# Entry to attention of a two-layer diffusion step: stores behind the loads, one low part on VectorE, key rows marked in a gap, rotary weights as one 64-column stationary

### What does this kernel compute?

```python
# layer 0: gated short convolution, then a squared-ReLU MLP
# layer 1: latent attention, then a squared-ReLU MLP
h = rmsnorm(x, norm1_g) * (1 + sc1) + sh1
q = rmsnorm(rmsnorm(h @ w_dq, q_norm_g) @ w_uq, qn_g)        # 384 -> 16 heads x 96
ckv, kpe = split(h @ w_dkv, [256, ])                          # kpe: 32 rotary columns, one for all heads
ckv = rmsnorm(ckv, kv_norm_g)
kn, v = split(ckv @ w_ukv, 64 + 64 per head)
k = rmsnorm(concat(kn, kpe), kn_g)                            # the norm of a head's key takes kpe in
q, k = rope_tail(q), rope_tail(k)                             # 2-D rotary on the last 32 of 96
o = block_attention(q, concat(k, k_cache), concat(v, v_cache)) @ w_o
# outputs: y_prompt, y_sample, new_ckv, new_kpe
```

### Which lines change?

- **Stores.** SyncE issues the load of block 7 ahead of the wait for the normalized ckv and the store of new_ckv, the loads of blocks 8 to 15 next, and only then waits for the rotary keys and stores new_kpe.
- **One low part.** The low part of block 8 (384 words) goes from GpSimd to VectorE, where it stands between `expand` of pair 0 and `key_inverse(0)`. The high part of block 7 (768 words) on ScalarE goes from the end of `queries(1)` to a place behind the third of the five pieces of `expand` of pair 0.
- **Key rows.** `mark_keys(0)` goes from its place ahead of `rotate_queries(1)` to a place between the low parts of blocks 1 and 2, behind waits for the sums product and for the block of hidden values.
- **Rotary weights.** High and low part of the 32 columns are written side by side, as 64 columns for each of the eight feature blocks. One matmul with 64 stationary columns makes high·high and low·high in separate rows, a second with the 32 high columns adds high·low: 4 matmuls for a feature block where there were 6. `kturn` becomes a matmul of 64 rows with `kpe_fold`, two 32 x 32 identities on top of each other, which adds the two row groups while it turns them. GpSimd makes `kpe_fold` at the start.

```diff
-    return "vector" if b < FIRST_INS or B_DQ < b < B_UQ or odd_late else "pool"
+    return "vector" if b < FIRST_INS or B_DQ < b < B_UQ or b == UQ_BLOCKS[3][1] or odd_late else "pool"
...
+        def kpe_words(part):
+            return hl_of(B_KPE)[:, 0, 0:KT * 2 * ROPE].rearrange("p (k n) -> p k n", k=KT)[:, :, part * ROPE:(part + 1) * ROPE]
+        def kpe_raw():
+            return raw_of(B_KPE)[0][:, :].rearrange("p (k n) -> p k n", k=KT)[:, :, P - ROPE:P]
...
+            b = B_UQ + RINGS[1][2] + RINGS[1][1]
+            load(b)
             sp.wait_ge(t_done, T_OWN)
             sp.dma_start(new_ckv, ckv[:, :, 0:NP]).then_inc(ckv_stored, 16)
+            for b in range(b + 1, B_WO):
+                load(b)
             freed(sp, ("kturn", 1))
             sp.dma_start(new_kpe, kpe[:, 0, :]).then_inc(kpe_stored, 16)
-            for b in range(B_UQ + RINGS[1][2] + RINGS[1][1], B_MLP1):
+            for b in range(B_WO, B_MLP1):
                 load(b)
...
+            pool.wait_ge(const_in, 16)
+            pool.tensor_tensor(kpe_fold[:, :], ident[0:2 * ROPE, 0:ROPE], ident[0:2 * ROPE, ROPE:2 * ROPE],
+                               ALU.add).then_inc(fold_set, 1)
...
-            for b in range(B_LAT + ahead, B_UQ + RINGS[1][2]):
+            for b in range(B_LAT + ahead, B_UQ + 2):
                 if lo_engine(b) == "pool":
                     split_lo(pool, b)
+            full(pool, ("mean", 3))
+            lo_ready(pool, B_UQ + 1)
+            pool.wait_ge(hidden_in, 16)
+            mark_keys(0)
+            for b in range(B_UQ + 2, B_UQ + RINGS[1][2]):
+                split_lo(pool, b)
...
             b = split_next(1)
-            lo_ready(pool, b - 1)
-            pool.wait_ge(hidden_in, 16)
-            mark_keys(0)
             rotate_queries(1)
...
-            act.activation(tmp[4][:, :], full(act, ("kpe",)), ACT.Copy).then_inc(free_of(("kpe",)), 1)
+            act.activation(tmp[4][0:2 * ROPE, :], full(act, ("kpe",))[0:2 * ROPE, :], ACT.Copy).then_inc(free_of(("kpe",)), 1)
...
-                if c + 1 < UQ_CHUNKS:
+                if c + 1 < UQ_CHUNKS and c != 1:
                     split_hi(UQ_BLOCKS[c][1] + RINGS[1][2])
...
             for i in range(5):
                 expand(0, i)
+                if i == 2:
+                    split_hi(UQ_BLOCKS[1][1] + RINGS[1][2])
...
-                ins = wide(kpe_out, kpe_w, tile_cols(k), h, k, k == 0, k == KT - 1)
+                both, high = slice(k * 2 * ROPE, (k + 1) * 2 * ROPE), slice(k * 2 * ROPE, k * 2 * ROPE + ROPE)
+                for z in range(2):
+                    pe.matmul(kpe_out[0:2 * ROPE, half(z)], kpe_w[:, 0, both], h[:, 0, k, half(z)],
+                              start=k == 0, stop=False, skip_group_check=True)
+                for z in range(2):
+                    ins = pe.matmul(kpe_out[0:ROPE, half(z)], kpe_w[:, 0, high], h[:, 1, k, half(z)],
+                                    start=False, stop=k == KT - 1, skip_group_check=True)
...
-                    ins = pe.transpose(out[:, tile_cols(t)], tmp[4][:, tile_cols(4 * i + t)], ident[:, :])
+                    ins = pe.matmul(out[:, t * ROPE:(t + 1) * ROPE], tmp[4][0:2 * ROPE, tile_cols(4 * i + t)], kpe_fold[:, :],
+                                    start=True, stop=True)
...
-                    got = full(dve, name).rearrange("p (t n) -> p t n", n=P)[:, :, P - ROPE:P]
+                    got = full(dve, name)[:, 0:4 * ROPE].rearrange("p (t n) -> p t n", n=ROPE)
...
             for i in range(5):
                 expand(0, i)
+            split_lo(dve, UQ_BLOCKS[3][1])
             key_inverse(0)
```

More of the change, by code:

```diff
@@ L303, in build @@
         kpe_sq = new("kpe_sq", [P, KTILES])
+        kpe_fold = new("kpe_fold", [2 * ROPE, ROPE])
         g_col = new("g_col", [P, 1])
@@ L431, in build @@
          tok_ready, kpe_ready, kT_hi_done, max_done, p_hi_done, p_lo_done, o_scaled, o_hi_done, o_lo_done,
-         up_out, up_relu, y_stored, ckv_stored, kpe_stored, gcol_set, columns_set, rot_set) = (sem(n) for n in (
+         up_out, up_relu, y_stored, ckv_stored, kpe_stored, gcol_set, columns_set, rot_set,
+         fold_set) = (sem(n) for n in (
             "half_full half_added value_low_out sums_out vec_loaded const_in edges_in tables_in "
@@ L438, in build @@
             "p_hi_done p_lo_done o_scaled o_hi_done o_lo_done up_out up_relu y_stored ckv_stored kpe_stored "
-            "gcol_set columns_set rot_set").split())
+            "gcol_set columns_set rot_set fold_set").split())
         def unit_ps(name):
@@ L485, in split_lo @@
             eng.wait_ge(w_hi_done, b + 1)
+            if b == B_KPE:
+                eng.tensor_tensor(kpe_words(1), kpe_raw(), kpe_words(0).bitcast(F32),
+                                  ALU.subtract).then_inc(w_lo_done[lo_engine(b)], 1)
+                return
             eng.tensor_tensor(hl_of(b)[:, 1, 0:words], raw_of(b)[0][:, 0:words], hl_of(b)[:, 0, 0:words].bitcast(F32),
@@ L602, in _, with mark_keys @@
             pool.tensor_copy(x_own[:, :, :], x[:, :, 0:OWN]).then_inc(own_copied, 1)
-            for b in range(B_LAT + ahead, B_UQ + RINGS[1][2]):
+            def mark_keys(s):
+                after(pool.memset(kT[s][QK:QROWS, 0, 0:N].bitcast(F32), 0.0))
+                after(pool.tensor_copy(kT[s][QK:QROWS, 0, N:KEYS], hidden[QK:QROWS, :]))
+                pool.memset(kT[s][QK:QK + 1, 0, :].bitcast(F32), 1.0).then_inc(rows_set, 1)
+                pool.wait_ge(rows_set, s + (2 if s else 1))
+            for b in range(B_LAT + ahead, B_UQ + 2):
                 if lo_engine(b) == "pool":
                     split_lo(pool, b)
+            full(pool, ("mean", 3))
[4 more added lines that the diff above has]
+                split_lo(pool, b)
             def scale_keys(p):
@@ L638, in rotate_queries @@
                     pool.wait_ge(q_rotated, 1)
[L640 to L645, removed]
             full(pool, ("kpe",))
@@ L657, in split_next @@
                 for k in range(b, b + n):
-                    split_lo(pool, k)
+                    if lo_engine(k) == "pool":
+                        split_lo(pool, k)
                 return b + n
@@ L665, in _ @@
             pool.memset(qT[QK:QROWS, 0, :].bitcast(F32), 1.0).then_inc(rows_set, 1)
-            pool.wait_ge(rows_set, 1)
+            pool.wait_ge(rows_set, 2)
             b = split_next(3)
@@ L716, in split_hi @@
                     full(act, LAST_UNIT[hl_before(b)])
-                act.activation(hl_of(b)[:, 0, 0:words], tile[:, 0:words], ACT.Copy).then_inc(w_hi_done, 1)
+                if b == B_KPE:
+                    act.activation(kpe_words(0), kpe_raw(), ACT.Copy).then_inc(w_hi_done, 1)
+                else:
+                    act.activation(hl_of(b)[:, 0, 0:words], tile[:, 0:words], ACT.Copy).then_inc(w_hi_done, 1)
             def square(src, width, cols=slice(0, N)):
@@ L1261, in kturn @@
                 freed(pe, ("kpe",))
+                pe.wait_ge(fold_set, 1)
                 out = fill(name)
                 for t in range(4):
-                    ins = pe.transpose(out[:, tile_cols(t)], tmp[4][:, tile_cols(4 * i + t)], ident[:, :])
+                    ins = pe.matmul(out[:, t * ROPE:(t + 1) * ROPE], tmp[4][0:2 * ROPE, tile_cols(4 * i + t)], kpe_fold[:, :],
+                                    start=True, stop=True)
                 filled(ins, name)
```

### What does the profiler show before the change?

One profiled execution on the slowest core, in us unless ns is written; L12 is line 12 of the kernel. 1 busy time (PEld: TensorE's weight loads), 2 busy tenths in 40 slices (PEclk: granted clock), 3 DMA queues, 4 the chain that ended last, 5 costly groups with the idle time before them and its releaser, 6 DMA issues.

```text
span 1534.1 us, 19100 instructions; the slowest of 8 cores (1526.1 to 1534.1 us)
## 1 busy us (share of the span) xinstructions
PE 1478.2 (96%) x7755; PEld 1271.5 (83%) x7755; DVE 878.3 (57%) x1112; ACT 514.2 (34%) x817; POOL 500.7 (33%) x277
## 2 busy tenths in 40 slices
PE   5899999999999999999999999999998999998998
PEld 4688888888788888888888888888778899898898
DVE  6874335575752534435252443526757777768887
ACT  4211111321430312112121212122346688855554
POOL 0032223122122222222212121212218645635886
PEclk8999999999999999999999999999999999999999
DMA  9442232143031231313132231313212100016775
GB/s 290 157 124 109 83 110 83 69 139 122 14 124 69 83 110 56 123 41 124 42 104 88 83 110 56 123 42 101 63 55 63 49 16 29 29 45 217 244 241 164
DMA packets 45418, 153.09 MB, mean 100 GB/s; under 512 B 5522, under 2 KB 8084, under 8 KB 45332
## 3 DMA queue, kind: packets, MB, share of 16 engines
q1 hardware_dynamic: 45332, 151.88, 29.8%
HBM read 151.10 MB, written 0.75 MB: 99 GB/s over the span
## 4 chain that ended last, share of the span: by engine, by line
PE 81%; DVE 10%; ACT 3%; issue 3%; DMA 2%; POOL 1%; SPq 1%; DVEq 0%; ACTq 0%; POOLq 0%
PE ps L1069 68%; PE ps L1347 3%; DVE up_sq L1976 3%; PE ps L1277 3%; PE ps L1076 2%; PE ps L1366 1%; DVE w_hl L486 1%; DMA shift_rows<-in_mod_rows_dram 1%; PE ps L1325 1%; DMA w_raw<-in_wall_dram 1%; PE ps L1077 1%; PE ps L1300 1%; ACT w_hl L717 1%; POOL w_hl L486 1%; DVE up_sum L1971 1%
## 5 line engine op out<-in xcount | busy, mean ns | idle before, releaser
L1069 PE MATMUL ps<-h,w_hl 128*128 128x512 f32 x3168 | 732.9, 393 | 14.8 <-DVE h L1583 5.0
L1069 PEld LDWEIGHTS ps<-h,w_hl 128*128 128x128 f32 x3168 | 597.2, 189 | 144.3 <-DVE h L1522 9.0
L486 POOL TENSOR_TENSOR w_hl<-w_raw,w_hl 128x1024 fp32r<-128x1024 f32 (+3 forms) x149 | 375.1, 2522 | 952.5 <-ACT w_hl L717 952.3
L1069 PE MATMUL ps<-hid,w_hl 128*128 128x512 f32 x1536 | 350.1, 390 | 0.0
L1069 PEld LDWEIGHTS ps<-hid,w_hl 128*128 128x128 f32 x1536 | 288.3, 188 | 59.6
L717 ACT ACTIVATE w_hl<-w_raw 128x1024 fp32r<-128x1024 f32 (+3 forms) x188 | 189.8, 1019 | 432.8 <-PE ps L1069 310.3
L1474 DVE CUSTOM_DVE_ANT_0 mod_raw<-mod_raw,cond_row 128x1024 f32<-128x1024 f32 x80 | 176.9, 2212 | 67.9 <-ACT tmp L784 66.3
L1545 DVE SCALAR_TENSOR_TENSOR x<-ps,mod,x 128x1024 f32<-128x1024 f32 (+1 forms) x77 | 93.5, 1214 | 186.8 <-PE ps L1069 186.0
L1687 DVE SCALAR_TENSOR_TENSOR tmp<-ps,tmp 128x1024 f32<-128x1024 f32 x32 | 39.2, 1225 | 165.5 <-ACT tmp L824 165.5
L824 ACT ACTIVATE tmp<-ps 128x1024 f32<-128x1024 f32 x32 | 32.9, 1028 | 210.2 <-PE ps L1069 210.2
L1076 PE MATMUL ps<-h_own,w_hl 128*128 128x296 f32 x256 | 66.1, 348 | 6.8 <-POOL w_hl L486 3.9
(11 more groups left out here) (189 smaller groups left out, 1506.2 us busy)
## 6 DMA issues: line engine op xcount, KB each, us to landing
w_raw<-in_wall_dram SPq DMA_DIRECT2D x172, 512.0 KB, 4.6
mod_raw<-in_mod_rows_dram SPq DMA_DIRECT2D x80, 512.0 KB, 4.6
x<-in_x_t_dram SPq DMA_DIRECT2D x8, 512.0 KB, 10.5
scale_rows<-in_mod_rows_dram SPq DMA_DIRECT2D x8, 512.0 KB, 19.4
shift_rows<-in_mod_rows_dram SPq DMA_DIRECT2D x8, 512.0 KB, 19.2
w_raw<-in_wall_dram SPq DMA_DIRECT2D x8, 256.0 KB, 2.6
w_raw<-in_wall_dram SPq DMA_DIRECT2D x4, 384.0 KB, 4.9
mod_raw<-in_wall_dram SPq DMA_DIRECT2D x2, 512.0 KB, 19.6
```

What stands on the lines that cost most here:

```text
L486: eng.tensor_tensor(hl_of(b)[:, 1, 0:words], raw_of(b)[0][:, 0:words], hl_of(b)[:, 0, 0:words].bitcast(F32), ALU.subtract).then_inc(w_lo_d ...
L1069: ins = pe.matmul(out[:, half(z)], w[:, a, cols], src[:, b, k, half(z)], start=first and n == 0, stop=last and n == 2)
```

### How long did it take before?

| | us |
|---|---|
| median of 3 runs | 1540.7 |
| lowest and highest | 1540.05 and 1647.62 |
| the profiled execution's own time | 1535.93 |
| its span, slowest core (core 4) | 1534.1 |
| spans of the eight cores | 1526.1 to 1534.1 |
| TensorE busy | 1478.2 |
| VectorE, ScalarE, GpSimd busy | 878.3, 514.2, 500.7 |

### Faster or slower?

Run time stayed within half a per cent, down by 0.45%.

The changed kernel takes 1534.5 us in the median against 1540.6 of the kernel before in the same set; the ratio is 0.9955 with an interval of 0.9943 to 0.9968, so 4.9 to 8.8 us less. A second set, on the chip of the last experiments, gave 1538.55 against 1543.45, ratio 0.9967 [0.9955, 0.9979]. A gain of 5 to 7 us was measured where 3.7 was forecast: 1534.5 for 1537.0. It lies in the stated range, but by its size it is the case of rival (a) (5.5 to 6 less, 1535) and not that of the forecast (2 to 5 less). By 2% it is "the same".

The account below looks back on a forecast made before the run. TensorE, 81% of the chain, bounds the kernel. Core 1: -0.47 - 3.66 + 0.24 + 0.9 - 0.45 = -3.44; the slowest core 3.7 less, so the median 1540.7 becomes 1537.0 us, range 1530.5 to 1542.5.

Parts of the forecast that it names:

- rival (a): Whole kernel: the clock dip vanishes on slow cores or the contention gain is 1; 5.5 to 6 us less, 1535; chance 0.16.
- The product itself: Rotary product on TensorE: 32 matmuls in place of 48 at 0.229 us each, 3.66 us less.
- Rival (d): Rotary product: narrow weight loads take 0.38 us and no longer hide; slower from 0.337 per matmul; +1.4, 1542.1; chance 0.07.
- The start of the product: Rotary product's wait for VectorE behind the column sums goes: 1.34 us less on core 4, 0.47 on core 1.
- What takes over: After the shorter product, ScalarE must be free to copy kpe: copy at 10.3 us from product start, not 10.08; 0.24 back.
- What is added to the rigid chain: Between rotary product and first scores: block 7's high part adds 0.8 us, block 8's low part 0.1; sum 0.9.
- The rigid chain: Fixed sequence from rotary product to first scores, starting when the product is done: 45.08 us on core 4, 45.04 on core 1.
- What GpSimd sheds: Moved marks are hidden; later low parts end earlier, so VectorE's addition falls from 1.30 to 0.84 us: 0.45 gained, bounds 0 and 1.
- The stores: Reordered SyncE loads and stores: block 7's load could go some 2.5 us earlier, but worth 0.
- rival (c): GpSimd's gap for the marks is missing, block 2's low part and later loads fall late; up to 2 back, 1538.7; chance 0.12.
- The clock: Rotary product on TensorE: the lower clock cost core 4 1.6 us; core 4 gains 4.3, or 5.9 if the dip goes.
- Rival (b): Entry to attention: longer wait before the last query product brings another 1.2 GHz stretch, 2.7 us; 1.0 gain left, 1539.7; chance 0.15.

Follow-up runs that it names:

- after_again: The changed kernel, unaltered, timed again in the second set: 1538.55 us against 1543.45 of the kernel before.
- pack_only: The kernel before with only the packed rotary weights, their product and the folded turn: 1536.66 us against 1541.6, ratio 0.9970.
- sched_only: The changed kernel with the old rotary product and turn, keeping the moved marks, parts and stores: 1539.47 us, 0.9987 of the kernel before.
- clock_fill: The changed kernel plus 8 unused matmuls behind the queries' turn and 6 ahead of the first scores; timed, 11.3 us below the kernel before, 6.4 below the changed.
- lo8_back: The changed kernel with block 8's low part back on GpSimd: copy of kpe to first scores 45.20 us against 44.48.
- marks_back: The changed kernel with `mark_keys(0)` back at its old place: copy of kpe to first scores 45.14 us against 44.48.
- fill_before: The kernel before plus 12 unused matmuls between column sums and rotary product: product start to copy of kpe 13.90 to 13.98 us on seven cores.

### Why was the prediction right, and where it was not?

**The product itself** came as said: a pair of matmuls in 0.465, 0.233 each against 0.229 assumed, 32 of them. Their weight loads on core 5 (shortest, median and longest in nanoseconds, first and last start, form):

```profile
L1274 PEld LDWEIGHTS ps<-h,w_hl x16: 133/134/138, 1135.5 to 1144.7; 128*64 128x64 f32 x16
L1277 PEld LDWEIGHTS ps<-h,w_hl x16: 107/108/112, 1135.8 to 1145.2; 128*32 128x32 f32 x16
```

A load of 64 columns takes 0.134 and one of 32 takes 0.108, where one of 128 takes 0.189: shorter, though by less than the columns fell, and all hidden under the 0.233 of a matmul. Rival (d), which took 0.38 for one, has fallen, as 0.233 is well under the turning point of 0.337. The rule of the Trainium skill that spoke for it ("TensorE: Matmul & The Clock Gate", section "Weight-path perf modes — Fast Weight Load (FWL) and DoubleRow") is not seen to act here: from 32 over 64 to 128 columns the three loads lie on one straight line, about 0.08 and 0.0008 for each column.

**The start of the product** was right in mechanism: it follows the sums within 0.01 on all eight cores of the profiled execution; before, it waited 0.4 to 1.6. In eleven of the 88 cores of all packed kernels it still waited 0.2 to 1.0 (core 1 of after_again, below).

**What takes over** was right: 10.3 forecast, 10.36 on the fastest core and 10.59 in the mean. TensorE waits in its turn for VectorE, 0.79 on core 5, and there the copy comes at 11.18. VectorE's row on that core says why:

```profile
1140.94 3.30 DVE L1792 SCALAR_TENSOR_TENSOR ckv<-ckv,vec,tmp 128x1024 f32<-128x1024 f32 x2 [1.32 <-ACT tmp L904]
```

Cores that GpSimd leaves alone need about 2.5 for it; here GpSimd was reading beside it:

```profile
1139.35 3.81 POOL L498 TENSOR_TENSOR w_hl<-w_raw,w_hl 128x768 fp32r<-128x768 f32 x2 [28.60 <-ACT w_hl L744]
1143.28 0.95 POOL L624 MEMSET kT<- 2x1024 f32 x1
```

**What is added to the rigid chain** failed. I put it at +0.9: +0.8 for block 7's high part, which holds (0.72), and +0.1 for block 8's low part, which measured -0.72. The error was to count the time that VectorE spends on the low part, and not the time for which it stood blocked behind GpSimd doing it. The row I had was the blocked one: 0.84 for 18 elements. The first-query-to-score distance came out 44.63, not 45.5. TensorE's wait ahead of the last query product was to grow from 4.14 to 5.3; it fell to 3.3 on all eight cores.

**The rigid chain** was taken to start when the product is done and to hold only its own work. Its length did stay, but not because nothing moved in it. On VectorE the arithmetic of the rotary keys stands beside GpSimd's low parts and rotations. Before, core 4, and after, core 5:

```profile
1158.05 1.16 DVE L1841 TENSOR_TENSOR rot_cos<-trig_q,g_q 128x64 f32<-128x64 f32 x1
1159.13 1.95 DVE L1843 TENSOR_TENSOR rot_sin<-trig_q,g_q 128x32 f32<-128x32 f32 x2
...
1162.39 1.77 DVE L1856 TENSOR_TENSOR k_rot<-k_rot,trig_k 128x144 f32<-128x144 f32 x2
```

```profile
1152.73 0.20 DVE L1878 TENSOR_TENSOR rot_cos<-trig_q,g_q 128x64 f32<-128x64 f32 x1
1152.86 0.28 DVE L1880 TENSOR_TENSOR rot_sin<-trig_q,g_q 128x32 f32<-128x32 f32 x2
...
1154.13 3.16 DVE L1893 TENSOR_TENSOR k_rot<-k_rot,trig_k 128x144 f32<-128x144 f32 x2
```

GpSimd's three low parts stand at 1157.83 to 1162.04 before and at 1153.68 to 1158.16 after. Before, they fell on the small products for the queries' angles, 3.0 long for what takes 0.4 alone; after, on the products of the keys. So VectorE copies the rotary keys 6.3 us after ScalarE's copy instead of 8.6, 2.2 earlier, and yet ends their sums of squares at 14.3 instead of 14.1, on all eight cores. In pack_only it is 14.28 against 14.07, and this is its 0.21. Up to 2 us of the packing's gain may lie here; no run takes GpSimd out of this place, so that is argued from the rows and not shown.

**What GpSimd sheds** was mis-sized: -0.45 forecast, -0.66 measured. The mechanism was right, but I let the addition fall to 0.84, which was itself a blocked one; it falls to 0.18. The marks themselves are hidden, as said; block 2's low part waited 0.88 for ScalarE behind them.

**The stores** at 0 held. `kturn` took 1.97 in 16 instructions where eight were expected, near the upper end of 0.5 to 2, and stays covered. ScalarE did wait 0.99 for block 5's load on core 5, the sign named for rival (c); its price did not come, as the chain there is as long as elsewhere.

**The clock** was the largest miss, a choice in the sum. I took the slowest core as one without a dip, and so left out 1.6 us that six of eight cores lost before and none loses after: start to copy is at most 11.18. That is the mechanism of rival (a), to which I gave 0.16, and it makes the mean gain of the product 4.53 where the two terms for a core without it give 3.4. In the other profiled executions it does come back: start to copy is above 11.7 on 13 of 88 cores of all packed kernels, against a dip on 10 of 16 in before and sched_only together. One of them, core 1 of after_again, TensorE and a window:

```profile
1136.65 0.67 PE L1274 MATMUL ps<-h,w_hl 128*64 128x512 f32 x2 [0.20 <-DVE ql L1783]
```

```profile
1138.00:1140.00 2.00, 2.00 (x9) 1.47 (x7) 0.38 (x2) 0.74 (x2) 1.27 (x1) 0.50 0.09 34
```

Behind a wait of 0.2 to 1.7 the dip came on 18 of 27 cores (before, sched_only and the packed kernels), without one on 5 of 77. So it goes with the wait, but a wait is neither needed nor enough: core 4 of clock_fill dips without one. Rival (b), another stretch at the low clock, did not come: the scores were slow on six cores before and on seven after, 0.19 in the mean.

**The sum.** Forecast for one core: -3.44. Measured in the mean: -5.20, so 1.76 more. The product gave 1.1 more, by the dip. The chain gave 0.8 more: low part 0.8, marks 0.2 and high part 0.1, less the 0.2 that packing alone added and a rest of 0.1. The start gave 0.1 less, by what came ahead of it, and scores and the rest nothing. That the number lies in the range is due to the range, which took in rival (a), and not to each term. The median of the runs fell by 6.05, with 4.9 to 8.8 for the interval; 5.2 in the mean of cores, or 5.8 from the end of the column sums on, is what the rows explain, and what is above it can't be told from the slowest core's luck.

### What carries over to other kernels?

Before costing a small VectorE operation, look at what GpSimd runs at that moment: if both end together, the duration is a wait, and work moved from GpSimd to VectorE can shorten the path by more than it adds. Weights with few columns are worth packing into one stationary when the moving side is the same; the price to use is that of a matmul with the same moving columns. Where TensorE is busy and yet slow behind a short wait, look at the granted clock, and try a few unused matmuls in the wait: that is cheap, and its place has to be found by trial. And when a piece of work moves to an earlier time, look at which instructions of the other engine it will now meet.

### What did the runs show of the hardware?

- An addition of 18 elements on VectorE took 0.18 us alone and 0.84 to 1.30 beside GpSimd's subtraction, ending 0.03 to 0.04 after it, on every core of before, pack_only, lo8_back and marks_back.
- Stationaries of 64 and 32 columns with 512 moving columns did not slow a matmul: 0.233 against 0.229. Their loads took 0.134 and 0.108, against 0.189 for 128 columns.
- The rotary product ran at the lower clock on 18 of 27 cores behind an idle wait of 0.2 to 1.7 us, and on 5 of 77 without one; 12 unused matmuls of 128 columns in the gap kept the upper clock on seven cores of eight.
- 14 more small unused matmuls ahead of the first scores kept their clock up on 24 cores of 24, where 12 alone did on 17 of 64. Why fill_before, whose fillers stand some 60 us earlier, and lo8_back, which has none of the added ones, have it up on eight and six cores stays open.
